# Order of the joint stage's loads and layout of the value scratch in an 8-core encoder block

## The diff under test

The loads of the joint stage are issued in another order. The value scratch is laid out as (head, partition, 2,048) and (pair of heads, partition, 2,048), so that it is stored in pieces of 512 bytes and loaded in rows of 8 KB. The gate scratch is stored as 8 neighbouring numbers a partition, and the last stage reads its rows through a view that undoes this. The own rows are added two to five steps later.

```diff
@@ -541,14 +541,12 @@
 
 def load_stick_values(eng, W, R, L, h):
 
-    source = W["vs"][:, h * P:(h + 1) * P].rearrange("(b p) n -> p b n", p=P)
-    eng.dma_start(L["vhead"][:, h % 2, :, :].bitcast(F32), source).then_inc(R["v_loaded"][SB_SIDE][h % 2], 16)
+    eng.dma_start(L["vhead"][:, h % 2, :, :].rearrange("p b n -> p (b n)").bitcast(F32), W["vs"][h]).then_inc(R["v_loaded"][SB_SIDE][h % 2], 16)
 
 
 def load_latent_pair(eng, W, R, L, pair):
 
-    source = W["vl"][:, pair * P:(pair + 1) * P].rearrange("(b p) n -> p b n", p=P)
-    eng.dma_start(L["vpair"][:, pair % 2, :, :], source).then_inc(R["v_loaded"][LATENT_SIDE][pair % 2], 16)
+    eng.dma_start(L["vpair"][:, pair % 2, :, :].rearrange("p b n -> p (b n)"), W["vl"][pair]).then_inc(R["v_loaded"][LATENT_SIDE][pair % 2], 16)
 
 
 def load_queries(eng, W, R, heads):
@@ -724,13 +722,13 @@
             def store_values(g, j):
                 r = value_slot(g, j)
                 t = (j - SBV) if j < LATE else late(j)
-                rows = slice(g * TG + t * P, g * TG + (t + 1) * P)
+                tile = slice((4 * g + t) * P, (4 * g + t + 1) * P)
                 if is_value(j):
                     sp.wait_ge(value_read, values_until(g, j))
-                    sp.dma_start(W["vl"][rows, :], value_place(g, j)).then_inc(vals_stored[r % 2], 16)
+                    sp.dma_start(W["vl"][:, :, tile].rearrange("q p n -> p q n"), value_place(g, j).rearrange("p (q n) -> p q n", n=P)).then_inc(vals_stored[r % 2], 16)
                 else:
                     sp.wait_ge(job_low, others_until(g, j))
-                    sp.dma_start(W["vs"][rows, :].rearrange("p (h n) -> p h n", h=HEADS), value_place(g, j).bitcast(F32)).then_inc(vals_stored[r % 2], 16)
+                    sp.dma_start(W["vs"][:, :, tile].rearrange("h p n -> p h n"), value_place(g, j).bitcast(F32)).then_inc(vals_stored[r % 2], 16)
 
             def load_table(g):
                 at_least(sp, latn_made, g)
@@ -1097,6 +1095,7 @@
     N = UNITS * HEADS
     LAG = 4
     STEPS = N + LAG + 3
+    OWN_STEPS = (26, 28, 31, 33)
     TURN_LATE, VALUES_LATE = 2, 3
     STEP = TG
     HALF = P // 2
@@ -1195,36 +1194,46 @@
                     rows = W["q"][HEADS + heads.start:HEADS + heads.stop].rearrange("h p t -> p h t")
                     sp.dma_start(mq[half_ * HD:(half_ + 1) * HD, heads, :].bitcast(F32), rows).then_inc(loaded, 16)
 
+            def store_gate(i):
+
+                sp.dma_start(W["gate"][i].rearrange("(p k) -> p k", p=P), R["mod"][:, (GATE1, GATE2)[i], :]).then_inc(gate_stored, 16)
+
             sp.dma_start(chunks, T["chunk_of_key"]).then_inc(table_loaded, 16)
             sp.dma_start(mask_q, T["mask_own"]).then_inc(table_loaded, 16)
             load_sb_values(0)
             sp.dma_start(krot[0:3 * ROPE, :].bitcast(F32), W["rot"]).then_inc(l_loaded, 16)
+            load_latent_keys(0)
             for part in range(3):
 
                 rows = W["qr"][part // 2].rearrange("(h p) q -> p h q", p=ROPE)
                 sp.dma_start(mq_r[part * ROPE:(part + 1) * ROPE, :, :].bitcast(F32), rows).then_inc(l_loaded, 16)
             load_latent_queries(slice(0, 2), l_loaded)
-            load_latent_keys(0)
             load_latent_values(0)
             load_sb_values(1)
+            load_latent_keys(1)
+            load_sb_keys(2)
             load_latent_queries(slice(2, HEADS), mq_loaded)
-            load_latent_keys(1)
+            load_sb_values(2)
+            load_latent_keys(2)
+            load_sb_keys(3)
             load_latent_values(1)
-            for i, gate in enumerate((GATE1, GATE2)):
-                sp.dma_start(W["gate"][i].rearrange("(k p) -> p k", p=P), R["mod"][:, gate, :], allow_slow_non_contiguous=True).then_inc(gate_stored, 16)
+            load_sb_values(3)
+            load_latent_keys(3)
+            for i in range(2):
+                store_gate(i)
             sp.wait_ge(tables_made, 2)
             sp.dma_start(xo[:, :, :], W["xo"].rearrange("(t p) n -> p t n", p=P)).then_inc(own_loaded, 16)
             for i, name in enumerate(("ln_in_g", "ln_in_b")):
                 sp.dma_start(rows_in[:, i, :], T[name].to_broadcast([P, D])).then_inc(own_loaded, 16)
-            for h in range(2, HEADS):
+            for h in range(4, HEADS):
                 load_sb_keys(h)
+                if h % 2 == 0:
+                    load_latent_values(h // 2)
                 load_sb_values(h)
                 load_latent_keys(h)
-                if h % 2 == 0 and h > 2:
-                    load_latent_values(h // 2)
-                if h == 5:
-                    for i in range(2):
-                        sp.dma_start(F["down_raw"][:, i, :, :], output_rows(T, i)).then_inc(wo_loaded, 16)
+                if h >= HEADS - 2:
+                    i = h - HEADS + 2
+                    sp.dma_start(F["down_raw"][:, i, :, :], output_rows(T, i)).then_inc(wo_loaded, 16)
             sp.wait_ge(gate_stored, 32)
             sp.wait_ge(xn_done, 4)
             for i in range(2):
@@ -1444,8 +1453,8 @@
                     stick_add((n - VALUES_LATE - 1) // UNITS)
                 if ends_head(m - 3):
                     latent_sum((m - 3) // UNITS)
-                if k in (21, 24, 26, 29):
-                    own_rows((21, 24, 26, 29).index(k))
+                if k in OWN_STEPS:
+                    own_rows(OWN_STEPS.index(k))
 
         @block.tensor
         def _(pe):
@@ -1655,6 +1664,13 @@
 
             return R["y_stick"][:, 2 * i:2 * i + 2, :] if i < 2 else ps_t[:, i - 2, :].rearrange("p (a b) -> p a b", a=2)
 
+        def by_piece(x):
+            return x.rearrange("p (k n) -> p k n", k=KD)
+
+        def gate_row(i):
+
+            return gates[:, i, :].rearrange("p (n k) -> p k n", k=KD)
+
         @block.sync
         def _(sp):
             def load_up(i):
@@ -1781,7 +1797,7 @@
 
                     if round_:
                         dve.wait_ge(x1_made, t + 1)
-                    own.step(nc.vector.tensor_tensor(z[:, t, :], ps_d[:, t, :], gates[:, round_, :], ALU.mult))
+                    own.step(nc.vector.tensor_tensor(by_piece(z[:, t, :]), by_piece(ps_d[:, t, :]), gate_row(round_), ALU.mult))
                     own.step(nc.vector.scalar_tensor_tensor(out=z[:, t, :], in0=xo[:, t, :], scalar=ALPHA, in1=z[:, t, :], op0=ALU.mult, op1=ALU.add))
                     layer_norm_moments(nc, own, z[:, t, :], stats, moments[:, t, :])
                 own.step(nc.vector.tensor_scalar(var[:, :], moments[:, :, 1], LN_EPS, None, ALU.add))
@@ -1915,7 +1931,7 @@
     out = nc.dram_tensor("out", (OWN, D), F32, kind="ExternalOutput").ap()
     W = {
         "k": nc.dram_tensor("k_scratch", (2 * HEADS, P, SEQ), F32).ap(),
-        "vs": nc.dram_tensor("vs_scratch", (SEQ, 2 * SBW), F32).ap(), "vl": nc.dram_tensor("vl_scratch", (SEQ, SBW), F32).ap(),
+        "vs": nc.dram_tensor("vs_scratch", (HEADS, P, SEQ), F32).ap(), "vl": nc.dram_tensor("vl_scratch", (HEADS // 2, P, SEQ), F32).ap(),
         "gate": nc.dram_tensor("gate_scratch", (2, D), F32).ap(),
 
         "q": nc.dram_tensor("q_scratch", (2 * HEADS, HD, 2 * OWN), F32).ap(),
```

## What the kernel has to compute

```python
x = layer_norm(x, ln_in_g, ln_in_b)                      # x (2048, 1024) float32
mod = silu(c) @ w_ada + b_ada                            # six rows: shift, scale, gate, twice
h = x * (1 + scale1) + shift1
sb_q, sb_k, sb_v, c_q, c_kv, k_rope = split(h @ w_in)    # 8 stick-breaking heads of 64
q_all = rms_norm(c_q) @ w_uq                             # 8 latent heads, 64 + 32 rotary
kv = rms_norm(c_kv) @ w_ukv                              # latent keys and values
# stick-breaking: A[t,s] = sigmoid(z_ts) * prod_{s<j<t} (1 - sigmoid(z_tj)), strictly causal
# latent: softmax with a mask causal by chunks of 64
mix = concat([sb_y, mla_y]) @ w_o
x = layer_norm(alpha * x + (1 + gate1) * mix, ln1_g, ln1_b)
ff = square(relu((x * (1 + scale2) + shift2) @ w_up)) @ w_down
x = layer_norm(alpha * x + (1 + gate2) * ff, ln2_g, ln2_b)
```

## Baseline

| | |
|---|---|
| time, median of 3 runs | 884.28 us (882.24 to 898.37) |
| the profiled execution's own time; its span | 883.22 us; 881.7 us (cores 873.4 to 881.7) |
| PE, DVE, ACT, POOL busy | 728.2, 482.6, 383.3, 253.0 us |
| DMA | 162.30 MB in 89,812 packets, mean 184 GB/s; under 2 KB 54,416 packets |
| store `vs_scratch<-k_vals` x16, 512 KB | 3.7 us from issue to landing |
| store `vl_scratch<-k_vals` x16, 256 KB | 3.7 us |
| load `r_wk<-k_scratch` x8, 1,024 KB | 10.8 us |
| load `l_kv<-k_scratch` x8, 1,024 KB | 8.5 us |
| load `l_vhead<-vs_scratch` x8, 1,024 KB | 7.8 us |
| load `l_vpair<-vl_scratch` x4, 1,024 KB | 12.8 us |
| store `gate_scratch<-r_mod` x2, 4 KB | 23.6 us |
| joint stage: TensorE's first and the next stage's first load | 400.51 us; 628.46 us |

### Profiler output for the unedited kernel

The page is one execution under the profiler, slowest core; times in us unless marked ns, Lnnn a source line. Parts: engine busy times, 40 slices in busy tenths (PEclk is TensorE's granted clock), DMA queues, the critical chain, the costliest instruction groups (busy, mean ns, idle before and its releaser), DMA issues. The chain is left out here.

```text
span 881.7 us, 13195 instructions; the slowest of 8 cores (873.4 to 881.7 us)
## 1 busy us (share of the span) xinstructions
PE 728.2 (83%) x4086; PEld 622.5 (71%) x4086; DVE 482.6 (55%) x761; ACT 383.3 (43%) x658; POOL 253.0 (29%) x167
## 2 busy tenths in 40 slices
PE   0858999999999999955744999999574989999992
PEld 0636887888788788744633887787453878999991
DVE  4583598567747736422532878876366273333336
ACT  3116533422512332324532887787423554555540
POOL 0005251401401130101210446643036592444420
PEclk9978999999999999987876999999795999999997
DMA  8994658745665725889969467640394454555501
GB/s 266 330 309 144 220 167 260 248 153 185 245 180 178 238 105 180 254 194 223 231 88 281 144 193 239 192 145 2 109 273 143 143 149 162 188 187 187 181 1 48
DMA packets 89812, 162.30 MB, mean 184 GB/s; under 512 B 6384, under 2 KB 54416, under 8 KB 86544
## 3 DMA queue, kind: packets, MB, share of 16 engines
q1 hardware_dynamic: 89744, 161.46, 60.7%
HBM read 126.56 MB, written 34.87 MB: 183 GB/s over the span
## 5 line engine op out<-in xcount | busy, mean ns | idle before, releaser
L1744 POOL TENSOR_TENSOR f_up_l<-f_up_raw,f_up_h 128x2048 fp32r<-128x2048 f32 x16 | 74.9, 4681 | 114.9 <-ACT f_up_h L1694 114.9
L1817 DVE TENSOR_TENSOR f_a_l<-f_act,f_a_h 128x256 fp32r<-128x256 f32 x32 | 29.2, 915 | 84.8 <-ACT f_a_h L1732 84.8
L105 PE MATMUL f_ps_u<-r_wk,f_up_h 128*128 128x256 f32 x256 | 73.3, 286 | 0.3 <-issue 0.3
L106 PE MATMUL f_ps_u<-r_wk,f_up_l 128*128 128x256 f32 x256 | 73.1, 286 | 0.0
L107 PE MATMUL f_ps_u<-r_wk,f_up_h 128*128 128x256 f32 x256 | 73.1, 286 | 0.0
L1775 DVE TENSOR_TENSOR f_down_l<-r_down_raw,f_down_h 128x2048 fp32r<-128x2048 f32 x18 | 44.7, 2481 | 41.9 <-ACT f_down_h L1699 41.9
L1699 ACT ACTIVATE f_down_h<-r_down_raw 128x2048 fp32r<-128x2048 f32 x20 | 38.2, 1912 | 38.5 <-PE f_ps_d L107 32.8
L105 PE MATMUL f_ps_d<-f_down_h,f_a_h 128*128 128x512 f32 x128 | 51.0, 399 | 3.7 <-DVE f_a_l L1817 3.6
L105 PEld LDWEIGHTS f_ps_u<-r_wk,f_up_h 128*128 128x128 f32 x256 | 49.9, 195 | 1.7 <-issue 0.7
L105 PE MATMUL a_ps<-a_h_h,a_wk_h 128*128 128x512 f32 x128 | 49.9, 390 | 1.2 <-PEq L82 1.2
L106 PE MATMUL f_ps_d<-f_down_h,f_a_l 128*128 128x512 f32 x128 | 50.9, 397 | 0.0
(11 more groups left out here) (289 smaller groups left out, 2041.2 us busy)
## 6 DMA issues: line engine op xcount, KB each, us to landing
a_raw<-ada_later SPq DMA_DIRECT2D x32, 512.0 KB, 4.3
f_up_raw<-w_up SPq DMA_DIRECT2D x16, 1024.0 KB, 7.4
r_down_raw<-w_down SPq DMA_DIRECT2D x16, 1024.0 KB, 6.0
k_scratch<-k_keys SPq DMA_DIRECT2D x28, 512.0 KB, 3.2
b_ada<-ada_first SPq DMA_DIRECT2D x8, 1024.0 KB, 15.6
a_x<-x SPq DMA_DIRECT2D x16, 512.0 KB, 7.3
vs_scratch<-k_vals SPq DMA_DIRECT2D x16, 512.0 KB, 3.7
r_wk<-k_scratch SPq DMA_DIRECT2D x8, 1024.0 KB, 10.8
```

The costliest lines, as they stand in the source:

```text
L105: pe.matmul(out, wh, xh, start=first, stop=False)
L106: pe.matmul(out, wl, xh, start=False, stop=False)
L1744: nc.gpsimd.tensor_tensor(up_l[:, i % SLOTS, :, :], up_raw[:, i % SLOTS, :, :], up_h[:, i % SLOTS, :, :].bitcast(F32), ALU.subtract).then_ ...
L1817: nc.vector.tensor_tensor(a_l[:, f % 3, :], act2[:, f % 2, :], a_h[:, f % 3, :].bitcast(F32), ALU.subtract).then_inc(al_made, 1)
```

## Timing with the edit

Run time went down by 2.5%.

| | before | after |
|---|---|---|
| time, median of 4 runs | 885.59 us (882.24 to 898.37) | 869.91 us (860.65 to 894.35) |
| ratio, 95% interval | | 0.9747 [0.9694, 0.9800] |
| joint stage, median of 8 cores (range) | 216.0 us (213.5 to 218.2) | 192.5 us (191.3 to 194.3) |
| TensorE's wait for head 2's stick-breaking keys, median | 25.0 us (19.2 to 27.4) | none |
| TensorE's waits for latent keys or queries, median | 5.6 us | 6.6 us |

The kernel became 2.5% faster, about 22 us of 885.59. In two executions of the kernel after, the profiled one (875.71 us) among them, two to four cores were granted a clock of only 0.87 to 0.91 and took longer, so the ratio is that of the other executions, and the rows of after are those of core 3 (span 855.3 us, clock 0.941), which was not one of these cores.

What follows compares the result with a forecast made beforehand. It took the joint stage's first 75 us as bound by loads, and 500 to 550 us by TensorE. Gains of 19.2 + 6.1 + 4 = 29 us, with 1 us off for value stores, gave 856 us, range 847 to 867.

Steps and rivals of the forecast that it cites:

- The path: Joint stage: its first 75 us are bound by loads; head 2's keys, issued late behind the gate stores, cause a 19.2 us wait.
- the hold of the issuing engine: Joint stage: two gate stores in 4-byte pieces held the queue's issuing engine for 20.38 us, so head 2's keys were issued late.
- My first theory: Joint stage: the order of the loads is the main cause; order and later own rows alone would give ratio 0.972 to 0.982.
- The sum of the waits, 19.2 + 6.1 = 25.3 us: Joint stage: 19.2 us waiting for head 2's stick-breaking keys and 6.1 us for head 1's latent keys both go.
- The wait of the first latent unit stays: Joint stage: head 0's half of the 12.2 us waits for latent keys stays, as it needs the same bytes.
- 4 us back from the clock: Joint stage: 23 matmuls at clock 0.57 give back some 2 us, and as much comes back after the wait.
- 1 us for the value stores in 512-byte pieces: Stage before the joint stage: value stores in 512-byte pieces, the last before the stage's end, take 1 us off the gain.
- The way to the slower side: Eight times the packets stall the two-slot value buffer over 1 us in each of 32 stores, giving about 888 us.
- Value loads in 8 KB rows cost and give nothing: Joint stage: value loads in 8 KB rows needn't be faster, but have a head's time, so they cost nothing.
- the stage after it ... keeps its length: The stage after the joint stage starts on the joint stage's end and takes as long as before.

## Looking back

### Why the prediction was right on the loads and missed two costs

The main cause of the gain is that the two gate rows are no longer written in 4-byte pieces. They fell from 2,048 pieces to 256 (packets under 512 B: 6,384 to 4,592, a difference of 1,792). With that part of the change alone the joint stage fell from 216.0 to 199.0 us, 17.0 of the 23.5 us that the whole change took off; with the order and the later own rows in place it was still worth 12.4 us (206.7 to 194.3). While the 4-byte pieces pass, the DMA engines move far less of the rest: from 440 to 450 us they moved 12 to 188 GB/s on the eight cores, and 220 to 333 with 32-byte pieces (12 against 333 on core 4). The order of the loads gave 6.9 us on top of the gate stores and the new layout, and 9.3 us by itself (206.7 us, together with the later own rows). The layout gave 2.4 us by itself (213.6 us), 4.0 us on top of the 32-byte gate stores and 1.8 us on top of all the rest, each within or near the spread.

Point by point:

- **The path.** The forecast said that the first 75 us of the joint stage hang on loads and that the gate stores' 20.38 us in the queue delay the keys of head 2. Right in what delays the keys: that wait was 25.0 us (median of 8 cores) and is gone, and with the old 4-byte stores and the new order it came back as 9.3 us before head 4. The keys landed 35.8 us after the start of the stage (median), and about 35 was forecast.
- **How the stores delay them.** The forecast blamed the hold of the issuing engine. That was the smaller part. With the 32-byte stores alone the keys were issued only 6 us earlier after the start of the stage (44.3 us against 50.4), while they landed 12.0 us after their issue instead of 23.0. The 20.38 us were one core's, the median was 15.1, and with 32-byte stores in the same place it was 13.7.
- **Which part does it.** It named both the order and the stores, without a share for each. My first theory behind it gave the order the larger part; the runs gave it to the stores, taken first (17.0 against 9.3 us) or last (12.4 against 6.9).
- **The sum of the waits, 19.2 + 6.1 = 25.3 us.** The medians give 25.0 + 5.6 us before and 6.6 us after, so 24.0 us. The sizes by wait were taken from one core, which had the smallest wait for head 2's keys and the largest for the latent keys; only their sum was typical.
- **The wait of the first latent unit stays.** Right: 6.6 us in the median after, as it still needs the same bytes.
- **4 us back from the clock.** With the own rows at their old steps the joint stage fell by 216.0 - 188.1 = 27.9 us, 3.9 more than the waits of 24.0. Right in size, but as a remainder: no run separates the clock from the rest of it. On TensorE's rows, the 25 us from 450 went from a clock of 0.54 to 1.00 on core 3.
- **1 us for the value stores in 512-byte pieces.** Not to be told apart: the joint stage began at 396.4 to 400.5 us before, on cores 2, 3, 6 and 7 of the kernel after at 397.7 to 405.1, and in the kernels that keep the old value stores anywhere from 392.4 to 408.1. The 512 KB store landed in 4.0 us against 4.2 on core 3. The way to the slower side, a stalled value buffer that would cost over 32 us, didn't come about; only the 16 stores of 4 KB rows got eight times the packets, the 16 of 2 KB rows four times.
- **Value loads in 8 KB rows cost and give nothing.** A small miss: the layout was worth 1.8 to 4.0 us of the stage, depending on what else was changed.
- **The step that failed: the joint stage gets all of it, and "the stage after it ... keeps its length".** The forecast read the two lesser edits of the diff as free. Moving the own rows from steps 21, 24, 26 and 29 to 26, 28, 31 and 33 cost 4.4 us (192.5 against 188.1 us with that line alone put back): GpSimd's operations on them, 2.39 us each, now stretch a VectorE operation on 8 elements to 3.2 us from 0.86, in two places, and in two windows of 10 us TensorE is busy for 7.7 us and its granted clock falls to 0.83 and 0.85. And the gate rows, now read with a step of 32 bytes, are multiplied in 2.06 us instead of 1.23. The two in the tail cost 1.7 us: from the start of the last product to the end it took 16.7 to 17.0 us in every kernel without that view and 18.3 to 18.7 in every kernel with it. The first two didn't lengthen their stretch beyond its spread (18.4 us from the first of them to the transposes in the median before, 18.5 after).

So 27.9 - 4.4 - 1.7 = 21.8 us, against the forecast 28 (29 less 1) and the measured 22.4 (0.0253 of 885.59; 17.7 to 27.1 by the interval). That the two agree to 0.6 us is partly chance. 0.9747 of 885.59 is about 863 us, inside the range of 847 to 867, above the 856 that was named; the median of all four executions, 869.91 us, is above the range.

The Trainium skill, SBUF — State Buffer, section "Door 1: The DMA port swizzle", says that SBUF is read in lines of 16 bytes and that a float32 access may step by 4 elements at most before each one pays for a new line. The gate view steps by 8, and the rows agree, 2.06 us against 1.23. DMA: Bandwidth & Descriptors of the Trainium skill, section "Specifications", puts the least transfer for the full rate at 512 bytes; a gate store of 4 KB needed 21.9 us to land in 4-byte pieces on core 3 and 9.8 us in 32-byte pieces with the same loads ahead of it, which agrees in direction (both kinds of piece are below 512 bytes).

What stays open: how much of the layout's 1.8 to 4.0 us is real, since the ranges overlap each time, and how the 4.4 us of the own rows divide between the held operation and the clock. The old gate stores with the new order and the new layout, and the order without the later own rows, were not tried.

### What to carry to other kernels

Count pieces and not bytes in a queue that feeds the critical stage: two stores of 4 KB in 4-byte pieces cost more of the stage (17.0 us with this part alone) than the order of the megabyte loads (9.3 us alone), and the wait appears at an innocent load further on. Look there at the landing time and at the GB/s, not only at the hold of the issuing engine. Give every line of the diff a price, the small ones too, above all where one moves an operation of GpSimd against VectorE or gives a steady operation a strided input. Here the kernel with the change but without the move of the own rows had the shortest joint stage (188.1 us); its time, 0.9649 of before, is not told apart from the 0.9747 of the whole change.

### What was not expected of the hardware

- 2,048 pieces of 4 bytes slowed a core's DMA for some 10 us, on one core nearly to a stop. From 440 to 450 us that core moved 12 GB/s with a DMA share of 0.58 in the kernel before and 333 GB/s with 32-byte pieces. With the new order and 4-byte pieces it moved 18 GB/s from 465 to 475 us, and 314 with 32-byte pieces, and a load of 1 MB issued behind the 4-byte stores took 29.4 us to land.
- The hold of the issuing engine needn't fall on the DMA with the many pieces. The same two 4-byte stores held the queue for 20.38 us on one core of the kernel before and for 3.47 us where they stood further back, and there the sixth DMA behind them was held for 21.28 us. Two 32-byte stores were held for 13.1 to 14.7 us behind value loads in 512-byte pieces, 3.0 to 3.7 us behind the same loads in rows of 8 KB, and 0.90 us in the kernel after.
- A VectorE operation on 8 elements took 3.2 us instead of 0.86 when it met one of 2.39 us on GpSimd. The cost to the stage, 4.4 us for two such places, was about that of the lost VectorE time (2 x 2.36 us), while two scans of 2.69 and 2.79 us instead of 1.28 with the old steps left TensorE's clock at 1.00 (core 3).
- One input read with a step of 32 bytes made a VectorE multiplication over 128x1024 float32 1.7 times as long (2.06 us against 1.23).
